# Third layer: receptance and key chunks as seven block products, decay and rate matmuls alternating on two column halves

## The chip, the cores and the metric

The kernel runs on one core of one Trainium2 chip. The metric is the device time of one execution in microseconds (us). PE is the matmul engine (TensorE) and PEld its weight loads, DVE is VectorE, ACT is ScalarE, POOL is GpSimd; SP (SyncE) issues most of the loads, and SPq is its DMA queue. L2067 is line 2067 of the kernel file.

## The reference, cut to what matters

512 tokens of width 1024 go through three layers of a mixer and a mixture of experts, all in float32. The change is in the mixer of the third layer, where six mixed inputs are made from the normalised tokens and multiplied with weights:

```python
xx = jnp.pad(x, ((0, 0), (1, 0), (0, 0)))[:, :-1] - x
xm = x[None] + xx[None] * mu[:, None, None, :]
r, k, v = jnp.einsum('nbsd,nde->nbse', xm[:3], w_rkv)
xv, xw, xa, xg = xm[2], xm[3], xm[4], xm[5]
w = -jax.nn.softplus(-(w0 + jnp.tanh(xw @ w1) @ w2)) - 0.5
a = jax.nn.sigmoid(a0 + (xa @ a1) @ a2)
g = jax.nn.sigmoid(xg @ g1) @ g2
```

`w_rkv` is three matrices of 1024 x 1024; `w1` (decay) and `a1` (rate) have 64 columns each, `g1` (gate) has 160. After this stage a recurrent scan over the tokens uses r, k, v, w and a.

## The kernel before

The program is a row of stages with a barrier of all engines between them. `norm_rkv_stage` (L1939) ends the second layer's normalisation and makes all products with `xm`; `wkv_stage` (L2141) is the scan. Work inside a stage is ordered by hand: each engine has its own instruction list and waits on semaphores of the others.

The weights come as chunks of 1024 x 512 (2 MB) through a ring of six slots; `load_chunk` (L166) loads the next one. In `norm_rkv_stage` the chunks are, from `first` on: two of v, two of r, two of k, two of the output matrix that a later stage needs. Slots `first+4` and `first+5` hold gathered expert rows until the normalisation has read them, slot `first+3` holds the three small matrices of decay, rate and gate, so these slots are filled late.

DVE makes the mixed inputs (`mix`, L1999, its instruction on L2002): eight `scalar_tensor_tensor` per name, one for each 128 rows of the width. v is mixed in four token tiles, the others over all 512 tokens. The results go to three places by turns (`buf`), so a mix waits until the products that read the place before are through: a waits for v, g for w (decay), r for a (rate).

PE takes `jobs` in order: eight of v (L2064), then w, a, g and g2 (L2055; w writes PSUM partitions 0 to 63, a 64 to 127), then sixteen of r and k (L2067). A job is eight matmuls with 512 moving columns, summed over the width in one PSUM bank; a matmul in float32 is two records in the trace. ACT copies each bank out (L2098). The stage ends when ACT has copied the last bank of k. DVE also scales the token rows (`gain_rows`, L286) after mixing w.

The second layer's stage, `norm_qkv_stage` (L1718), has the products of its chunks in another form. A chunk is cut in 2 x 2 blocks, and so are the tokens; from sums and differences of blocks, seven products of blocks give the result that eight would give directly. A product is 8 matmuls of 256 moving columns (`product_half`, its instruction on L1688). One chunk is a unit; the order is:

```python
FACTORS = {1: ("A11", "B11"), 2: ("A12", "B21"), 3: ("S4", "B22"), 4: ("A22", "T4"),
           5: ("S1", "T1"), 6: ("S2", "T2"), 7: ("S3", "T3")}
UNIT_ORDER = (1, 2, 6, 7, 5, 4, 3)
JOINS = ("C11", "U2", "U3", "C22", "U4", "C21", "C12")
```

S1 to S4 are sums of token blocks (`token_sum`, L1707) and T1 to T4 of weight blocks (`weight_sum`, L1711), each one DVE instruction of 128 x 1024. ACT copies product 1 out, and DVE adds the other products from PSUM in seven `join` steps for each unit (L1876 to L1891, 128 x 512 each).

Of the kernel before, what the change touches and what calls it, by code (L numbers as in the profile page):

```python
# [14 lines left out]
P = 128  # L15
T = 512
# [60 lines left out]
def build(nc, a, out, stop=None):  # L77
    ctx = ExitStack()
    with ctx:
# [39 lines left out]
        def slot(n):  # L119
            return ring[:, n * NK * CH:(n + 1) * NK * CH]  # L120
# [1818 lines left out]
        def norm_rkv_stage(alpha, w1, w2, slots_i):  # L1939

            first, y1, y2 = after_experts(2)
            mixes = {"v": 2, "w": 3, "a": 4, "g": 5, "r": 0, "k": 1}
            order = list(mixes)
# [8 lines left out]
            chunk_of = {"v": 0, "r": 2, "k": 4}  # L1952
            done = {"v": 8, "w": 9, "a": 10, "g2": 12, "r": 20}
            param_turned, lora_in = pe_c, rows_spread
            t0, n0, l0, d0 = param_turned.take(1), tail_bases(), loaded.total, dve_b.take(1)
            m0, e0, p0, r0 = mm.take(28), ev.take(28), mixer_params.take(16 * 8), lora_in.take(16 * 3)
            x0, c0 = dve_a.take(NT + 5), consts.take(3)
            for c in range(6):
                used[first + c] = (mm.sem, m0 + (7, 8, 16, 20, 24, 28)[c])
            with nc.Block() as block:  # L1960
                @block.sync
                def _(sp):
                    def load(dst, src):
                        sp.dma_start(dst, src).then_inc(mixer_params.sem, 16)

                    sp.wait_ge(consts.sem, c0 + 1)
                    load(param_rows[0:6 * NK, :], a["rw_mu_2"][0].rearrange("n (k p) -> (n k) p", p=P))
                    r_k = a["rw_r_k_2"][0].rearrange("h n -> (h n)")
                    for n, src in ((K_K, a["rw_k_k_2"][0]), (K_A, a["rw_k_a_2"][0]), (W0, a["rw_w0_2"][0]),
                                   (A0, a["rw_a0_2"][0]), (R_K, r_k)):  # L1970
                        load(param_rows[(6 + n) * NK:(7 + n) * NK, :], src.rearrange("(k p) -> k p", p=P))
# [12 lines left out]
                    sp.wait_ge(mixer_params.sem, p0 + 16 * 8)  # L1984

                @block.gpsimd
# [8 lines left out]
                @block.vector  # L1995
                def _(dve):
                    link = Chain(dve, dve_chain)

                    def mix(n, of):  # L1999
                        name = order[n]  # L2000
                        for k in range(NK):
                            ins = dve.scalar_tensor_tensor(buf[name][:, k, of], xx[:, k, of], mu[:, mixes[name], k:k + 1],  # L2002
                                                           xT[:, k, of], ALU.mult, ALU.add)
                        ins.then_inc(dve_a.sem, 1)

                    def mix_tile(j):
                        of = slice(j * P, (j + 1) * P)
                        if j == 0:
                            dve.wait_ge(consts.sem, c0 + 3)
                        dve.wait_ge(act_b.sem, n0["taken"] + 2 * j + 2)  # L2010
                        if j == 0:
                            dve.tensor_tensor(xx[:, :, 1:P], xT[:, :, 0:P - 1], xT[:, :, 1:P], ALU.subtract)
# [3 lines left out]
                        mix(0, of)  # L2016

                    for j in range(NT):
                        update_rows(dve, link, j, n0, y1, y2, w1, w2)
                        if j > 0:  # L2020
                            mix_tile(j - 1)
                    mix_tile(NT - 1)
                    mix(1, slice(0, T))
                    dve.wait_ge(loaded.sem, l0)
                    for j in range(NT):
                        ins = gain_rows(dve, link, j)
                    ins.then_inc(dve_b.sem, 1)
                    for n, free_after in ((2, "v"), (3, "w"), (4, "a")):
                        dve.wait_ge(mm.sem, m0 + done[free_after])
                        mix(n, slice(0, T))  # L2030
                    mix(5, slice(0, T))

                @block.tensor
                def _(pe):
# [4 lines left out]
                    for n, job in enumerate(jobs):  # L2039
                        if n >= 8:  # L2040
                            pe.wait_ge(ev.sem, e0 + n - 7)
                        bank = ps[:, n % 8, :]
                        name = job[0]
                        xm = buf[name]
                        if name == "v":
                            pe.wait_ge(dve_a.sem, x0 + job[2] + 1)
                        else:
                            pe.wait_ge(dve_a.sem, x0 + NT + order.index(name))
                        if job == "w":
                            pe.wait_ge(lora_in.sem, r0 + 16 * 3)  # L2050
                        if len(job) < 3:
                            w, o = {"w": (lora_w, bank[0:64, :]), "a": (lora_a, bank[64:128, :]), "g": (lora_g[:, :, 0:P], bank),
                                    "g2": (lora_g[:, :, P:GATE_LORA], bank[0:GATE_LORA - P, :])}[job]
                            for k in range(NK):
                                ins = pe.matmul(o, w[:, k, :], xm[:, k, :], start=(k == 0), stop=(k == NK - 1))  # L2055
                        else:
                            _, c, j = job
                            ch = first + chunk_of[name] + c
                            if j == 0:
                                wait_chunk(pe, ch)  # L2060
                            w = slot(ch % SLOTS).rearrange("p (k n) -> p k n", k=NK)
                            for k in range(NK):
                                if name == "v":
                                    ins = pe.matmul(bank, xm[:, k, j * P:(j + 1) * P], w[:, k, :],  # L2064
                                                    start=(k == 0), stop=(k == NK - 1))
                                else:
                                    ins = pe.matmul(bank, w[:, k, j * P:(j + 1) * P], xm[:, k, :],  # L2067
                                                    start=(k == 0), stop=(k == NK - 1))
                        ins.then_inc(mm.sem, 1)
                        if n < NT - 1:  # L2070
                            if n == NT - 2:
                                pe.wait_ge(consts.sem, c0 + 3)
                            turn_rows(pe, n + 1, n0)

                @block.scalar
                def _(act):
# [10 lines left out]
                    for n, job in enumerate(jobs):  # L2087
# [5 lines left out]
                            act.wait_ge(dve_b.sem, d0 + 1)  # L2093
                        else:
                            name, c, j = job
                            src, f = bank, ACT.Copy
                            dst = v3[:, j, c * CH:(c + 1) * CH] if name == "v" else (rT if name == "r" else k3)[:, 4 * c + j, :]
# [813 lines left out]
```

## Time and profile before

| | us |
|---|---|
| median of 3 runs | 2666.22 (2662.79 to 2668.34) |
| profiled execution | 2666.24 |
| its span from first to last instruction | 2664.5 |
| PE busy in it | 2294.9 (86%) |
| DVE busy | 1014.3 (38%) |
| ACT busy | 557.0 (21%) |

The profile is of one execution. A span can be read stage by stage: the stage that the change touches has its matmuls from 1553 to 1751 us, the stage with block products in the second layer from about 705 to 849 us. Starts are microseconds from the span's start.

### The profile page before, as it was taken

To read this page: it belongs to the slowest core of one execution; us is meant where nothing else is said; L and a number is where in the kernel's file an instruction comes from. 1 tells how busy PE (TensorE), PEld (TensorE's weight loads), DVE (VectorE), ACT (ScalarE), POOL (GpSimd) and SP (SyncE) were. 2 spreads that over 40 slices of the span, in tenths; PEclk is the share of its full clock that TensorE was granted. 3 is DMA by queue.
4 is the path that set the end of the run, shared out by engine and by line. 5 is a ranking of instruction groups with operands and counts; after the bars stand their busy time and mean duration, and the time that the engine had idled before them with its cause. 6 is when DMAs were issued, how large, how long until landed. Compare 5 with 4: busy or idle time off the path is not lost. (4 is left out here: it accounts for less than half of the span.)

```text
span 2664.5 us, 86585 instructions
## 1 busy us (share of the span) xinstructions
PE 2294.9 (86%) x37592; PEld 1618.5 (61%) x37593; DVE 1014.3 (38%) x2634; ACT 557.0 (21%) x1209; POOL 290.6 (11%) x487
## 2 busy tenths in 40 slices
PE   8997988788899897999767789978888988788986
PEld 4445546666687745777545543458887466566763
DVE  1206342222553844333212263046775443222323
ACT  2036211111301721111001031034342111111111
POOL 1001222222100010000000010012332100000001
PEclk9998999999999999999889889989999999899998
DMA  9602169998404008789999942000001279999996
GB/s 347 254 32 95 49 249 373 407 371 323 166 33 160 1 19 345 327 329 428 429 429 428 400 145 103 0 25 3 3 5 54 94 311 427 429 429 428 415 428 250
DMA packets 92273, 635.60 MB, mean 239 GB/s; under 512 B 22741, under 2 KB 43481, under 8 KB 58090
## 3 DMA queue, kind: packets, MB, share of 16 engines
q1 hardware_dynamic: 48272, 584.61, 53.2%
q0 software_dynamic: 12752, 29.14, 3.4%
q10 hardware_dynamic: 31114, 19.86, 2.4%
q8 instruction: 107, 1.75, 0.3%
q14 instruction: 28, 0.23, 0.0%
HBM read 588.42 MB, written 45.12 MB: 238 GB/s over the span
## 5 line engine op out<-in xcount | busy, mean ns | idle before, releaser
L1323 PE MATMUL ps<-ring,arena 128*32 128x128 f32 x13184 | 413.8, 285 | 112.8 <-DMA ring<-in_experts 72.6
L1323 PEld LDWEIGHTS ps<-ring,arena 128*32 128x32 f32 x13184 | 382.9, 115 | 156.7 <-issue 76.9
L1382 ACT ACTIVATE arena<-ps 128x64 f32<-128x64 f32 x292 | 65.5, 224 | 1080.6 <-PE ps L1323 951.5
L1534 DVE TENSOR_TENSOR arena<-arena,ps 128x64 f32<-128x64 f32 x292 | 64.7, 222 | 591.1 <-ACT arena L1382 591.1
L1334 PE MATMUL ps<-ring,arena 128*32 128x256 f32 x3296 | 205.7, 385 | 36.2 <-DVE arena L1537 22.5
L1300 PE MATMUL ps<-x_tok,arena 128*32 128x256 f32 x3456 | 212.4, 385 | 15.5 <-DVE arena L1437 8.3
L1323 PE MATMUL ps<-arena 128*32 128x128 f32 x5504 | 176.3, 287 | 46.1 <-DMA arena<-in_experts 33.6
L1323 PEld LDWEIGHTS ps<-arena 128*32 128x32 f32 x5504 | 161.9, 115 | 66.4 <-DMA arena<-in_experts 40.0
L1334 PEld LDWEIGHTS ps<-ring,arena 128*32 128x32 f32 x3296 | 107.1, 110 | 114.0 <-issue 30.6
L1273 PE MATMUL ps<-ring,arena 128*128 128x512 f32 x384 | 172.1, 604 | 3.4 <-PEq L2753 1.7
L1300 PEld LDWEIGHTS ps<-x_tok,arena 128*32 128x32 f32 x3456 | 117.8, 112 | 72.2 <-issue 22.2
L552 PE MATMUL ps<-xt_mem,ring 128*128 128x512 f32 x320 | 137.9, 593 | 0.0
L1550 DVE COPY arena<-ps 128x256 f32<-128x256 f32 x146 | 62.0, 425 | 184.7 <-DMA xybuf<-arena 97.3
L1273 PEld LDWEIGHTS ps<-ring,arena 128*128 128x128 f32 x384 | 72.9, 194 | 90.0 <-issue 89.7
L2067 PE MATMUL ps<-arena,ring 128*128 128x512 f32 x256 | 110.1, 592 | 0.0
L552 PEld LDWEIGHTS ps<-xt_mem,ring 128*128 128x128 f32 x320 | 60.6, 190 | 76.5 <-issue 76.4
L1210 POOL DMA_DIRECT2D arena<-xbuf x168 | 83.8, 499 | 197.5 <-DVE arena L1517 174.6
L1374 ACT ACT_TABLE_LOAD x73 | 93.7, 1283 | 31.0 <-DVE arena L1508 26.3
L1334 PE MATMUL ps<-xt_mem,arena 128*32 128x256 f32 x1376 | 84.8, 381 | 15.8 <-DVE arena L1537 9.1
L1517 DVE STREAM_TRANSPOSE arena<-ps 128x256 f32<-128x256 f32 x107 | 48.2, 450 | 108.6 <-PE ps L1300 104.0
L2067 PEld LDWEIGHTS ps<-arena,ring 128*128 128x128 f32 x256 | 48.6, 190 | 61.6 <-issue 61.6
L1537 DVE STREAM_TRANSPOSE arena<-arena 128x64 f32<-128x64 f32 x292 | 71.9, 246 | 10.0
(489 smaller groups left out, 3124.8 us busy)
## 6 DMA issues: line engine op xcount, KB each, us to landing
ring<-in_experts SPq DMA_DIRECT2D x165, 2048.0 KB, 21.6
arena<-in_experts SPq DMA_DIRECT2D x50, 2048.0 KB, 24.3
xt_mem<-in_experts SPq DMA_DIRECT2D x25, 2048.0 KB
ring<-in_mixer_chunks SPq DMA_DIRECT2D x24, 2048.0 KB, 13.1
xybuf<-arena ACTq DMA_DIRECT2D x602, 32.0 KB, 6.8
xybuf<-arena SPq DMA_DIRECT2D x1, 9216.0 KB, 50.8
xbuf<-arena SPq DMA_DIRECT2D x1, 9216.0 KB, 32.1
arena<-xbuf POOLq DMA_DIRECT2D x168, 32.0 KB, 6.6
```

Of the source, the lines that this page charges most:

```text
L552: ins = pe.matmul(bank, w[:, k, j * P:(j + 1) * P], xT[:, k, :], start=(k == 0), stop=(k == NK - 1))
L1210: pool.dma_start(x_in[to, b, :], xbuf[bass.ds(start, BLK), q * W:(q + 1) * W]).then_inc(s_loaded[b], 16)
L1273: ins = pe.matmul(ps[:, 2 * j + c, :], mT[:, k, j * P:(j + 1) * P], w[:, k, :], start=(k == 0), stop=(k == NK - 1))
L1300: ins = pe.matmul(ps[to, 5, 0:W], one_hot[:, j, :], x_tok[:, j, q * W:(q + 1) * W], start=(j == 0), stop=(j == NT - 1))
L1323: ins = pe.matmul(ps[at, 2 + half, 0:P], xg[:, k, :], w_gu[half][:, k, q, :], start=(k == 0), stop=(k == NK - 1))
L1334: ins = pe.matmul(ps[at, 4, 0:W], hT[:, f, :], w_d[:, f, q * W:(q + 1) * W], start=(f == 0), stop=(f == NT - 1))
L1374: act.preload_act_table(ACT.Silu)
L1382: act.activation(silu_g[:, half, :], ps[:, 2 + half, 0:HALF], ACT.Silu).then_inc(s_silu[half], 1)
L1534: dve.tensor_tensor(hidden[:, half, :], silu_g[:, half, :], ps[:, 2 + half, HALF:P], ALU.mult)\
L1537: dve.transpose(hT[:, 2 * half:2 * half + 2, :].rearrange("p f s -> p (f s)"), hidden[:, half, :])\
L1550: dve.tensor_copy(y_sb[:, b, :], ps[:, 4, 0:W]).then_inc(s_y, 1)
L2067: ins = pe.matmul(bank, w[:, k, j * P:(j + 1) * P], xm[:, k, :], start=(k == 0), stop=(k == NK - 1))
```

## The change

In `norm_rkv_stage` the chunks of r and k are made by seven block products each, with the helpers of the second layer: four units of one chunk. DVE gets 16 weight sums, 8 token sums and 28 joins, ACT four copies in place of sixteen. w and a are made by one loop in which a matmul of w (PSUM partitions 0 to 63 of one bank) and one of a (64 to 127 of the next) follow each other.

The places of the mixed inputs change: a is mixed into slot `first+4`, right after w and ahead of `gain_rows`; g takes the place of v, k goes to slot `first`, r is mixed in place over the tokens. DVE's order is now w, a, `gain_rows`, g (after v's products), the weight sums of unit 0, k, r, the token sums of r (after g2), the weight sums of unit 1, then joins and further sums. SP loads chunk `first+5` early as before, `first+4` after the products of a, `first+3` after g2 as before, and the two chunks of the output matrix, `first+7` after unit 2 and `first+6` after unit 3, where both were loaded after g2.

```diff
-            buf = {"v": k3, "w": rT, "a": k3, "g": rT, "r": k3, "k": xx}
+            a_mem, k_mem = slot((first + 4) % SLOTS), slot(first % SLOTS)
+            buf = {"v": k3, "w": rT, "a": a_mem.rearrange("p (k t) -> p k t", k=NK), "g": k3, "r": xT,
+                   "k": k_mem.rearrange("p (k t) -> p k t", k=NK)}
...
-            jobs += [(n, c, j) for n in "rk" for c in range(2) for j in range(4)]
...
+            UNITS = 4
+            made_order = [(p, u) for u in range(UNITS) for p in UNIT_ORDER]
+            join_order = [(n, u) for u in range(UNITS) for n in JOINS]
...
+            def emptied(p, u):
+                return copied(u) if p == 1 else joined(EMPTIED[p], u)
...
+            xs = [with_token_sums(buf["r"], arena[:, NK * T:2 * NK * T]), with_token_sums(buf["k"], xt_mem[:, :])]
+            sums_mem = [slot((first + 1) % SLOTS)[:, 0:3072], arena[:, 3 * NK * T:3 * NK * T + 3072]]
...
+            for c, last_use in enumerate((3, 2, 0, 1, 2, 3)):
+                used[first + c] = made(3, last_use)
...
                     sp.wait_ge(stat.sem, n0["stat"] + NT)
-                    for n in range(first + 4, first + SLOTS):
-                        load_chunk(sp, n)
+                    load_chunk(sp, first + 5)
                     sp.wait_ge(dve_b.sem, d0 + 1)
                     load(w2a2[0:64, :], a["rw_w2_2"][0])
                     load(w2a2[64:128, :], a["rw_a2_2"][0])
+                    sp.wait_ge(mm.sem, m0 + done["a"])
+                    load_chunk(sp, first + 4)
                     sp.wait_ge(mm.sem, m0 + done["g2"])
                     load_chunk(sp, first + 3)
-                    stream_mixer(sp, first + SLOTS, first + 8)
+                    stream_mixer(sp, first + SLOTS + 1, first + SLOTS + 2)
+                    stream_mixer(sp, first + SLOTS, first + SLOTS + 1)
...
+                    def weight_sums(u):
+                        wait_chunk(dve, first + 2 + u)
+                        if u >= 2:
+                            dve.wait_ge(*made(4, u - 2))
+                        weight_sum(dve, 3, w[u]).then_inc(weights_summed.sem, 1)
...
                     mix_tile(NT - 1)
-                    mix(1, slice(0, T))
+                    mix("w", slice(0, T))
+                    mix("a", slice(0, T))
                     dve.wait_ge(loaded.sem, l0)
                     for j in range(NT):
                         ins = gain_rows(dve, link, j)
                     ins.then_inc(dve_b.sem, 1)
-                    for n, free_after in ((2, "v"), (3, "w"), (4, "a")):
-                        dve.wait_ge(mm.sem, m0 + done[free_after])
-                        mix(n, slice(0, T))
-                    mix(5, slice(0, T))
+                    dve.wait_ge(mm.sem, m0 + done["v"])
+                    mix("g", slice(0, T))
+                    weight_sums(0)
+                    mix("k", slice(0, T))
+                    mix("r", slice(0, T))
+                    dve.wait_ge(mm.sem, m0 + done["g2"])
+                    dve.wait_ge(dve_a.sem, x0 + NT + mixed["r"])
+                    token_sums(0)
+                    weight_sums(1)
+                    for u in range(UNITS):
+                        for name in JOINS:
+                            join(name, u)
+                            if (name, u) == ("C21", 1):
+                                token_sums(2)
+                        if u < 2:
+                            weight_sums(u + 2)
...
+                            for k in range(NK):
+                                last = k == NK - 1
+                                w_ins = pe.matmul(bank[0:64, :], lora_w[:, k, :], xm[:, k, :], start=(k == 0), stop=last)
+                                a_ins = pe.matmul(ps[64:128, (n + 1) % 8, :], lora_a[:, k, :], buf["a"][:, k, :], start=(k == 0), stop=last)
...
+                    for u in range(UNITS):
+                        wait_chunk(pe, first + 2 + u)
+                        if u % 2 == 0:
+                            pe.wait_ge(dve_a.sem, x0 + NT + mixed["rk"[u // 2]])
+                        for p in UNIT_ORDER:
+                            if p in (6, 7, 3):
+                                pe.wait_ge(*tokens_ready({6: 2, 7: 3, 3: 4}[p], u))
+                            if p in (6, 4):
+                                pe.wait_ge(*weights_ready({6: 2, 4: 4}[p], u))
+                            n = made_order.index((p, u))
+                            if n >= 8:
+                                pe.wait_ge(*emptied(*made_order[n - 8]))
+                            else:
+                                pe.wait_ge(ev.sem, e0 + n + 5)
+                            product(pe, p, xs[u // 2], w[u], bank_of[p, u], False).then_inc(mm.sem, 1)
...
+                    for u in range(UNITS):
+                        act.wait_ge(*made(1, u))
+                        act.activation(to[u]["C22"], bank_halves(bank_of[1, u]), ACT.Copy).then_inc(ev.sem, 1)
```

## Rows read from the trace of the kernel before

**Rows 1.** The page's head: span, then busy time of each engine.

```profile
span 2664.5 us, 86585 instructions
PE 2294.9 (86%) x37592; PEld 1618.5 (61%) x37593; DVE 1014.3 (38%) x2634; ACT 557.0 (21%) x1209; POOL 290.6 (11%) x487
```

**Rows 2.** Windows: busy us of each engine, then granted clock, DMA share, GB/s.

```profile
1613.80:1640.50 26.70, 26.70 (x65) 8.62 (x64) 21.46 (x32) 4.95 (x6) 0.00 (x0) 1.00 0.00 0
1640.50:1750.70 110.20, 110.14 (x257) 48.56 (x256) 0.00 (x0) 9.57 (x17) 0.00 (x0) 1.00 0.14 57
775.90:848.60 72.70, 72.68 (x337) 63.65 (x335) 28.29 (x33) 3.08 (x4) 1.17 (x2) 1.00 0.32 118
```

**Rows 3.** Timeline of PE, third layer: start, us, line, tile, count.

```profile
1579.40 34.50 PE L2064 MATMUL ps<-ring,arena 128*128 128x512 f32 x80
1613.83 26.74 PE L2055 MATMUL ps<-arena,ring 128*64 128x512 f32 x64
1640.50 110.13 PE L2067 MATMUL ps<-arena,ring 128*128 128x512 f32 x256
```

**Rows 4.** Timeline of ACT, same stage; in brackets idle time and releaser.

```profile
1613.94 0.60 ACT L2098 ACTIVATE arena<-ps 128x512 f32<-128x512 f32 x1 [6.27 <-PE ps L2064]
...
1620.95 0.59 ACT L2098 ACTIVATE rows<-ps 64x512 f32<-64x512 f32 x1 [5.11 <-PE ps L2055]
1626.56 0.59 ACT L2098 ACTIVATE rows<-ps 64x512 f32<-64x512 f32 x1 [5.02 <-PE ps L2055]
...
1633.63 0.60 ACT L2098 ACTIVATE rows<-ps 128x512 f32<-128x512 f32 x1 [5.17 <-PE ps L2055]
1640.61 0.59 ACT L2098 ACTIVATE small<-ps 32x512 f32<-32x512 f32 x1 [6.39 <-PE ps L2055]
...
1750.68 0.60 ACT L2098 ACTIVATE arena<-ps 128x512 f32<-128x512 f32 x1 [6.27 <-PE ps L2067]
```

**Rows 5.** Timeline of DVE, same stage: mixes, and the last of eight row scalings.

```profile
1583.36 7.49 DVE L2002 SCALAR_TENSOR_TENSOR arena<-arena,xt_mem 128x128 f32<-128x128 f32 x16
...
1599.21 1.23 DVE L289 TENSOR_TENSOR x_tok<-x_tok,rows 128x1024 f32<-128x1024 f32 x1
1613.94 5.39 DVE L2002 SCALAR_TENSOR_TENSOR arena<-arena,xt_mem 128x512 f32<-128x512 f32 x8 [13.51 <-PE ps L2064]
...
1626.57 10.69 DVE L2002 SCALAR_TENSOR_TENSOR arena<-arena,xt_mem 128x512 f32<-128x512 f32 x16 [0.23 <-PE ps L2055]
```

**Rows 6.** Windows of L2055 alone: PE records in flight (x), PEld, clock.

```profile
1619.40:1620.40 1.00, 1.00 (x7) 0.41 (x6) 1.00 0.00 0
1622.00:1623.00 1.00, 1.00 (x4) 0.34 (x3) 1.00 0.00 0
```

**Rows 7.** Timeline of PE, second layer, units of seven products.

```profile
800.07 7.07 PE L1688 MATMUL ps<-xt_mem,ring 128*128 128x256 f32 x32
...
824.25 7.07 PE L1688 MATMUL ps<-xt_mem,ring 128*128 128x256 f32 x32
...
844.96 3.62 PE L1688 MATMUL ps<-arena,ring 128*128 128x256 f32 x16
```

**Rows 8.** Timeline of DVE, second layer: a token sum, four weight sums, last join.

```profile
719.37 1.23 DVE L1707 TENSOR_TENSOR arena<-xt_mem 128x1024 f32<-128x1024 f32 x1 [0.68 <-ACT xt_mem L282]
...
800.88 4.87 DVE L1711 TENSOR_TENSOR ring<-ring 128x1024 f32<-128x1024 f32 x4
...
848.62 0.69 DVE L1891 TENSOR_TENSOR arena<-ps,arena 128x512 f32<-128x512 f32 x1 [2.77 <-PE ps L1688]
```

**Rows 9.** Loads: SP's issue after g2; a chunk's landing; windows before it.

```profile
1640.61 1.28 SPq L167 DMA_DIRECT2D ring<-in_mixer_chunks  x3
...
ring<-in_mixer_chunks SPq DMA_DIRECT2D x1, 2048.0 KB, 9.0
...
1620.00:1640.50 20.50, 20.50 (x51) 6.48 (x47) 16.08 (x24) 3.07 (x4) 0.00 (x0) 1.00 0.00 0
```

**Rows 10.** Timeline of POOL: first instruction of the scan's stage.

```profile
1751.54 0.53 POOL L2290 MEMSET arena<- 128x512 f32 x1 [208.74 <-POOLq L1960]
```

More of the change, by code:

```diff
@@ L1957, in norm_rkv_stage, with made, joined, copied @@
             x0, c0 = dve_a.take(NT + 5), consts.take(3)
-            for c in range(6):
-                used[first + c] = (mm.sem, m0 + (7, 8, 16, 20, 24, 28)[c])
+            def made(p, u):
+                return mm.sem, m0 + 12 + made_order.index((p, u)) + 1
+            def joined(name, u):
+                return combined.sem, cb0 + join_order.index((name, u)) + 1
+            def copied(u):
+                return ev.sem, e0 + 12 + u + 1
+            def emptied(p, u):
+                return copied(u) if p == 1 else joined(EMPTIED[p], u)
@@ new lines, in weights_ready, with tokens_ready @@
+            def weights_ready(n, u):
+                return weights_summed.sem, ws0 + 4 * u + (3, 1, 2, 4).index(n) + 1
+            def tokens_ready(n, u):
+                return tokens_summed.sem, ts0 + 4 * (u // 2) + n
+            xs = [with_token_sums(buf["r"], arena[:, NK * T:2 * NK * T]), with_token_sums(buf["k"], xt_mem[:, :])]
+            sums_mem = [slot((first + 1) % SLOTS)[:, 0:3072], arena[:, 3 * NK * T:3 * NK * T + 3072]]
+            w = [with_weight_sums(slot((first + 2 + u) % SLOTS).rearrange("p (k n) -> p k n", k=NK), sums_mem[u % 2]) for u in range(UNITS)]
@@ L1960, in norm_rkv_stage @@
+            to = [result_blocks((rT, k3)[u // 2][:, 4 * (u % 2):4 * (u % 2) + 4, :], False) for u in range(UNITS)]
+            bank_of = {job: (12 + n) % 8 for n, job in enumerate(made_order)}
+            for c, last_use in enumerate((3, 2, 0, 1, 2, 3)):
+                used[first + c] = made(3, last_use)
             with nc.Block() as block:
@@ L1997, in _, with mix @@
                     link = Chain(dve, dve_chain)
-                    def mix(n, of):
-                        name = order[n]
+                    def mix(name, of):
                         for k in range(NK):
@@ L2015, in mix_tile @@
                             link(dve.tensor_tensor(xx[:, :, of], xT[:, :, j * P - 1:(j + 1) * P - 1], xT[:, :, of], ALU.subtract))
-                        mix(0, of)
+                        mix("v", of)
                     for j in range(NT):
@@ new lines, in join @@
+                    def join(name, u):
+                        c = to[u]
+                        p = {"C11": 2, "U2": 6, "U3": 7, "C22": 5, "U4": 5, "C21": 4, "C12": 3}[name]
+                        bank = bank_halves(bank_of[p, u])
+                        dve.wait_ge(*made(p, u))
+                        if name == "C11":
+                            dve.wait_ge(*copied(u))
+                            ins = dve.tensor_tensor(c["C11"], bank, c["C22"], ALU.add)
+                        if name == "U2":
+                            ins = dve.tensor_tensor(c["C12"], bank, c["C22"], ALU.add)
+                        if name == "U3":
+                            dve.wait_ge(*joined("U2", u))
+                            ins = dve.tensor_tensor(c["C21"], bank, c["C12"], ALU.add)
+                        if name == "C22":
+                            dve.wait_ge(*joined("U3", u))
+                            ins = dve.tensor_tensor(c["C22"], bank, c["C21"], ALU.add)
+                        if name == "U4":
+                            ins = dve.tensor_tensor(c["C12"], bank, c["C12"], ALU.add)
+                        if name == "C21":
+                            ins = dve.tensor_tensor(c["C21"], c["C21"], bank, ALU.subtract)
+                        if name == "C12":
+                            dve.wait_ge(*joined("U4", u))
+                            ins = dve.tensor_tensor(c["C12"], bank, c["C12"], ALU.add)
+                        ins.then_inc(combined.sem, 1)
@@ L2047, in _ @@
                         else:
-                            pe.wait_ge(dve_a.sem, x0 + NT + order.index(name))
+                            pe.wait_ge(dve_a.sem, x0 + NT + mixed[name])
                         if job == "w":
                             pe.wait_ge(lora_in.sem, r0 + 16 * 3)
-                        if len(job) < 3:
-                            w, o = {"w": (lora_w, bank[0:64, :]), "a": (lora_a, bank[64:128, :]), "g": (lora_g[:, :, 0:P], bank),
-                                    "g2": (lora_g[:, :, P:GATE_LORA], bank[0:GATE_LORA - P, :])}[job]
+                            pe.wait_ge(dve_a.sem, x0 + NT + mixed["a"])
@@ new lines, in _ @@
+                            w_ins.then_inc(mm.sem, 1)
+                            ins = a_ins
+                        elif job == "a":
+                            continue
+                        elif len(job) < 3:
+                            lw, o = {"g": (lora_g[:, :, 0:P], bank), "g2": (lora_g[:, :, P:GATE_LORA], bank[0:GATE_LORA - P, :])}[job]
+                            for k in range(NK):
+                                ins = pe.matmul(o, lw[:, k, :], xm[:, k, :], start=(k == 0), stop=(k == NK - 1))
@@ L2056, in _ @@
                         else:
                             _, c, j = job
-                            ch = first + chunk_of[name] + c
                             if j == 0:
-                                wait_chunk(pe, ch)
-                            w = slot(ch % SLOTS).rearrange("p (k n) -> p k n", k=NK)
+                                wait_chunk(pe, first + c)
+                            vw = slot((first + c) % SLOTS).rearrange("p (k n) -> p k n", k=NK)
                             for k in range(NK):
[L2063 to L2068, printed above, removed]
+                                ins = pe.matmul(bank, xm[:, k, j * P:(j + 1) * P], vw[:, k, :], start=(k == 0), stop=(k == NK - 1))
```

26 lines of the change are left out of this document (19 added, 7 removed).

## The prediction

> **What bounds the kernel now.** The page comes first: PE is busy for 86% of a span of 2664.5 us, DVE for 38% [rows 1]. That is a mean over stages, and the chain of waits on the page covers little more than the program's last piece, so it says nothing of a stage in the middle. The windows of the stage do: between 1613.8 and 1750.7 us PE has no idle time to speak of, at a granted clock of 1.00, its upper level of 2.4 GHz [rows 2]. There the time is the sum of the matmuls. The timeline of PE gives its parts: v until 1613.83, decay, rate and gate 26.7 us, r and k 110.13 us [rows 3]. ACT ends the stage: it copies a bank out within 0.6 us of each job and the last at 1750.68 to 1751.28 [rows 4]; the scan's stage begins at 1751.54, 0.26 us later [rows 10]. DVE stands idle for most of this time [rows 2, 5]. So whatever PE saves here is saved in full, as long as DVE, which gets the work in exchange, stays behind PE.
>
> **r and k.** Removed are sixteen jobs, 110.13 us. Added are four units of seven products. The trace holds the same units with the same helpers in the second layer: they start at 800.07 and 824.25, so one takes 24.18 us, and the last runs from 824.25 to 844.96 + 3.62 = 848.58, 24.33 us with its tail [rows 7]. Four in a row take 3 x 24.18 + 24.33 = 96.87 us, 13.26 us less. The bounds: exactly 7/8 of the old time would be 96.4 us (0.5 better); a unit that is not shorter at all would give nothing of the 13.26. I take 96.87: weight loads are busy for 63.65 of 72.7 us there, against 48.56 of 110.2 in the old form, and still PE is never idle [rows 2], so the doubled number of weight loads has its cover, and its price is already in the 24.18.
>
> **Decay and rate.** w takes 7.01 us (eviction at 1613.94 to eviction at 1620.95), but a only 5.61, though it is as long; g takes 7.07 and g2 6.98 [rows 4]. The reason is in the windows: a's mix ended at 1613.94 + 5.39 = 1619.33 [rows 5], and from then on seven records of L2055 are in flight within a microsecond, where four are when a runs alone [rows 6]. So a ran beside the end of w, on the other column half, and each half kept its pace: the overlap from about 1619.5 to 1620.9 is what a was short by. Now a's mix is made 5.39 us after that of w, ahead of the row scalings, at about 1596 us, and both are there long before v ends. I expect the pair to be done in about the time of one. Bounds: 7.0 us, and 14.0 (twice w) if the halves run in turn. If records were issued strictly in program order, a would trail by one record, 6.87 / 16 = 0.43 us; I take half of this, 7.2 us.
>
> The Trainium skill speaks against it: "TensorE: Matmul & The Clock Gate", Part 3 (packing small matmuls), says that a weight load overlaps running matmuls only when its row group differs, and that matmuls keep program order; two column halves share all their rows. By that rule the pair would gain little, and the sum would be that of the second rival below. The rows of this trace show overlap between column halves, so I go by them.
>
> **When r starts.** Two things must be there. PE: 1613.94 + 7.2 + 7.07 + 6.98 = 1635.2, less the 0.11 us by which PE's next start at 1640.50 preceded the eviction at 1640.61 [rows 3, 4], so 1635.1. DVE: the mix of g begins at 1613.94 when v is done, as that of a did, 5.39; the weight sums of unit 0, 4.87; k and r, 10.69 [rows 5, 8]: 1634.9. They nearly meet, so a faster pair would bring only 0.2 us more. r starts 5.4 us earlier than at 1640.50. The place of a and k in ring slots costs DVE nothing that the rows show: operands and sizes of a mix are the same.
>
> **What is hidden.** In unit 0 products 1 and 2 need no sums; product 6 is due at 1635.1 + 7 = 1642.1. The token sums start after g2 at 1635.2, 1.23 each [rows 8], four by 1640.1: covered with 4 us left for the second, the one due first. Chunk `first+3` is issued by SP after g2, alone on an empty queue; one chunk landed 9.0 us after its issue, when another was queued behind it [rows 9], so it is there at 1644. DVE waits for it, does 4.87 us of weight sums until 1649, and behind this wait stand the joins of unit 0, whose first product is ready at 1642. PE comes to the chunk at 1659.3 and needs the bank of that first join only at 1662.7: 15 us of cover for the chunk, 13 for the join. After that a unit costs DVE 4.87 + 7 x 0.69 = 9.7 us, in units 1 and 2 at most 4.9 more, out of 24.18. k's token sums wait for product 4 of unit 1, end at about 1685.7 and are first needed at 1690.4 (the second of the four lies at 1683.2). The row scalings end 5.4 us later, at 1605.8 instead of 1600.44, and release ACT's copy of w, due at 1621, and two small loads that the next stage reads. ACT loses twelve copies that cost nothing: it is idle 6.27 us before each [rows 4]. If all this cover were gone, the sums for one unit (up to 9.8 us) would stand on PE's path.
>
> **The end.** PE ends at 1635.1 + 96.87 = 1731.97. The last join begins 0.04 us after the last matmul and takes 0.69 [rows 7, 8]: 1732.70, against 1751.28 [rows 4]. SP issues one load after the last product, 1.28 / 3 = 0.43 us [rows 9], which the join covers. Saved: 5.4 + 13.26 - 0.1 = 18.6 us. The chunk `first+6` now travels at the start of the scan's stage, ahead of that stage's three loads on SP's queue. What they bring (scale, offset and gate rows) is used from the scan's third turn on, so I cost this at nothing; its price, if something early waited on it, is one landing, 9.0 us.
>
> The profiled execution took 2666.24, 1.74 us more than its span, and lies 0.02 us from the median of the runs. 2666.24 - 18.6 = 2647.7 us, -0.7%. Differences below 0.2% (5.3 us) can hardly be told from no change with this kernel.
>
> **Rivals.**
> 1. A wait at the scan's start: `first+6` delays its loads by up to 9.0 us. For it: the queue is SP's only one. Against: nothing in the first turns names these loads. Time up to 2656.7, middle 2652.
> 2. The halves run in turn. For it: the program asks for strict alternation, which this trace has not shown (there a's list followed w's). Against: rows 6. The pair takes 14.0, r starts at 1641.9, the time is 2654.5.
> 3. The change doesn't do what it says: a unit takes as long as the old chunk, 27.5 us, because sums or banks hold PE up. Only the 5.4 us at the front stay, 2660.9, just at the bound of no change. Against: rows 7 show four units with no gap.
> 4. Slower: chunk `first+3` comes late. PE stands at unit 1 until it lands, and then about 2 us more, since weight sums (4.87) and join (0.69) must run within the 3.5 us of product 1. Its cover ends 24 us after the issue; it eats the whole gain at 41 us, and makes the kernel slower by over 0.2% from 46 us on, some five times the 9.0 us of the row. Time then 2672 or more.
>
> **How the numbers follow.** Forecast 0.77, its own range 2644.5 to 2650.5 (0.5 us of the products, 0.4 of the pair, 0.5 of the tail, and the 2.8 us by which runs of one kernel differ from their median). Rival 1 0.06, rival 2 0.10, rival 3 0.04, rival 4 0.03. Two in ten left out allows 2644 to 2655: it takes in rival 2 and most of rival 1. Faster by over 0.2%: forecast, rivals 1 and 2, 0.93. Within 0.2%: rival 3, 0.04. Slower: rival 4, 0.03.
>
> **What would show it.** Right: evictions of w and a at 1621 within 0.5 us of each other; r's first product at 1635; four units of 24.2 us at clock 1.00 with no idle time above 0.5 us in PE; the scan's stage from 1732.9. Wrong: a's eviction at 1628 (rival 2); PE idle before product 6 of unit 0 or 2, waiting for token sums; PE idle before unit 1, waiting for a load; a granted clock below 1.00 in the products; a first turn of the scan that is longer than before.

## The result and the profile after

The changed kernel took 2640.45 us, the median of four runs (2635.92 to 2643.31), against 2664.51 for four runs of the kernel before in the same comparison: a ratio of 0.9909, 95% interval 0.9887 to 0.9931. It is faster, as forecast, but by 24 us and not 18.6, and 2640.45 lies below the range, which began at 2644.

The profiled execution took 2639.65 us, its span is 2638.0. First the timeline of PE in the touched stage: start, duration, line, tile, count.

```profile
1547.33 8.62 PE L2159 MATMUL ps<-ring,arena 128*128 128x512 f32 x16 [6.71 <-DVE arena L2031]
...
1572.14 34.50 PE L2159 MATMUL ps<-ring,arena 128*128 128x512 f32 x80
1606.57 0.64 PE L2143 MATMUL ps<-arena,ring 128*64 128x512 f32 x1
1606.58 0.64 PE L2144 MATMUL ps<-ring 128*64 128x512 f32 x1
...
1613.59 14.12 PE L2152 MATMUL ps<-arena,ring 128*128 128x512 f32 x32
1627.64 7.17 PE L1688 MATMUL ps<-xt_mem,ring 128*128 128x256 f32 x32
...
1651.92 7.07 PE L1688 MATMUL ps<-xt_mem,ring 128*128 128x256 f32 x32
...
1720.98 3.62 PE L1688 MATMUL ps<-xt_mem,ring 128*128 128x256 f32 x16
```

Decay (L2143) and rate (L2144) start 0.01 us apart and go on in step. v ends at 1606.57 where it ended at 1613.83 [rows 3]: everything up to there, untouched by the change, is already 7.26 us earlier. The stage itself starts 5.64 us earlier (1525.69 against 1531.33), and most of the other 1.62 us is v's first job, 8.62 us here and 10.19 in the kernel before. From v's end the numbers are those of the prediction: r starts 21.07 us later (21.27 forecast), the four units take 1720.98 + 3.62 - 1627.64 = 96.96 us (96.87 forecast).

The timeline of ACT and of DVE around it, and the first instruction of the scan's stage on POOL:

```profile
1606.68 0.60 ACT L2203 ACTIVATE arena<-ps 128x512 f32<-128x512 f32 x1 [6.27 <-PE ps L2159]
...
1613.69 1.21 ACT L2203 ACTIVATE rows<-ps 64x512 f32<-64x512 f32 x2 [5.11 <-PE ps L2144]
...
1627.75 0.59 ACT L2203 ACTIVATE small<-ps 32x512 f32<-32x512 f32 x1 [6.39 <-PE ps L2152]
```

```profile
1606.68 5.39 DVE L2031 SCALAR_TENSOR_TENSOR arena<-arena,xt_mem 128x512 f32<-128x512 f32 x8 [8.20 <-PE ps L2159]
...
1622.08 5.38 DVE L2031 SCALAR_TENSOR_TENSOR xt_mem<-arena,xt_mem 128x512 f32<-128x512 f32 x8
1627.75 1.23 DVE L1707 TENSOR_TENSOR arena<-xt_mem 128x1024 f32<-128x1024 f32 x1 [0.29 <-PE ps L2152]
...
1636.83 1.23 DVE L1711 TENSOR_TENSOR arena<-ring 128x1024 f32<-128x1024 f32 x1 [4.33 <-DMA ring<-in_mixer_chunks]
...
1724.64 0.69 DVE L2094 TENSOR_TENSOR arena<-ps,arena 128x512 f32<-128x512 f32 x1 [2.77 <-PE ps L1688]
```

```profile
1725.61 0.53 POOL L2398 MEMSET arena<- 128x512 f32 x1 [188.50 <-POOLq L1988]
```

Decay and rate are evicted together, 7.01 us after v. r's mix ends at 1627.46, PE is through with g2 at about 1627.64: they nearly meet, as worked out. DVE waits 4.33 us for the late chunk and no PE instruction waits for it. Windows of the two stretches, busy time of PE, PEld, DVE, ACT, POOL, then clock, DMA share and GB/s:

```profile
1606.60:1627.60 21.00, 21.00 (x65) 6.82 (x64) 20.71 (x28) 4.94 (x6) 0.00 (x0) 1.00 0.27 100
1627.60:1724.60 97.00, 97.00 (x449) 85.04 (x448) 41.51 (x47) 2.98 (x5) 0.00 (x0) 1.00 0.12 44
```

PE has no idle time at a clock of 1.00, with DVE busy for 41.51 of 97 us behind it. From v's end to the scan's stage it is 119.04 us, against 1751.54 - 1613.83 = 137.71 before [rows 3, 10]: 18.67 us less. Behind the scan's start the two traces differ by 0.6 us. The question for the experiments is where the other 5 us come from, and whether each part is worth what the sum gave it.

### The profile page after: what moved, and what is told of

The parts are those of the page before. It is cut to its first block and busy times, and to the rows that moved or that the text cites. A ratio compares the mean times of both kernels' runs of the same rounds, so it can differ in the third digit from the quotient of the medians.

```text
span 2638.0 us, 87033 instructions
## 1 busy us (share of the span) xinstructions
PE 2273.6 (86%) x37784; PEld 1652.5 (63%) x37785; DVE 1061.3 (40%) x2686; ACT 549.8 (21%) x1197; POOL 290.6 (11%) x487
## 5 line engine op out<-in xcount | busy, mean ns | idle before, releaser
L1323 PE MATMUL ps<-ring,arena 128*32 128x128 f32 x13184 | 410.7, 284 | 111.3 <-DMA ring<-in_experts 73.8
L1323 PEld LDWEIGHTS ps<-ring,arena 128*32 128x32 f32 x13184 | 380.8, 115 | 154.7 <-issue 74.2
L1323 PE MATMUL ps<-arena 128*32 128x128 f32 x5504 | 174.4, 286 | 48.3 <-DMA arena<-in_experts 36.3
L1323 PEld LDWEIGHTS ps<-arena 128*32 128x32 f32 x5504 | 161.4, 115 | 67.5 <-DMA arena<-in_experts 42.3
L1688 PE MATMUL ps<-xt_mem,ring 128*128 128x256 f32 x352 | 78.4, 379 | 0.0
L1537 DVE STREAM_TRANSPOSE arena<-arena 128x64 f32<-128x64 f32 x292 | 71.8, 246 | 10.2 <-DVE arena L1534 0.2
L1334 PEld LDWEIGHTS ps<-xt_mem,arena 128*32 128x32 f32 x1376 | 43.7, 111 | 49.8 <-issue 11.7
```

The costliest lines, as they stand in the source:

```text
L1323: ins = pe.matmul(ps[at, 2 + half, 0:P], xg[:, k, :], w_gu[half][:, k, q, :], start=(k == 0), stop=(k == NK - 1))
L1334: ins = pe.matmul(ps[at, 4, 0:W], hT[:, f, :], w_d[:, f, q * W:(q + 1) * W], start=(f == 0), stop=(f == NT - 1))
L1537: dve.transpose(hT[:, 2 * half:2 * half + 2, :].rearrange("p f s -> p (f s)"), hidden[:, half, :])\
L1688: ins = pe.matmul(ps[:, bank, half * HT:(half + 1) * HT], lhs, rhs, start=(k == 0), stop=(k == 3))
```

## The experiments

Theory S: the change is worth the 18.7 us of its stage, and the rest is what untouched stages vary by. Theory C: the change makes untouched stages faster too. Theory L came up on the way: any edit gives a program an offset of some us in stages that it doesn't touch.

**The changed kernel again** (no edit).

> The changed kernel again. In its first trace the scan's stage begins 119.04 us after the end of v's products, against 137.71 before: 18.67 us less, as the sum said; but the stage itself began 5.64 us earlier (1525.69 against 1531.33), and v took 1.6 us less because its first products had the low clock for a shorter time. Theory S: only the 18.7 us belong to the change; the rest is what untouched stages vary by from one execution to the next. Then this run is about 18.7 us faster than the kernel before (ratio 0.993), the distance from v's end to the scan is again 119.0, and the start of the stage lies anywhere between about 1525 and 1532. Theory C: the changed program is faster outside the stage too, in every execution (other places in memory, other instruction loads): ratio 0.991, start of the stage at 1525.7 within 1 us.

2641.65 against 2664.92 us, ratio 0.992 (0.9904 to 0.9936); 119.03 us from v's end to the scan's stage, which now began at 1527.2, half a microsecond beyond the range that theory C named. Neither theory is excluded: 18.7 us is a ratio of 0.9930, inside the interval; the centre is still lower.

**The kernel before again** (no edit).

> The kernel before, timed against itself. Theory S: a ratio of 1.000 within about 0.002, and a start of the third layer's stage that is not 1531.3 again but differs by some us, while v's end to the scan's stage is 137.7 within 0.2. Theory C: the start of the stage is again 1531.3 within 1 us.

2664.93 against 2664.92 us, ratio 1.0001 (0.9991 to 1.0011); 137.71 us again, and the stage's start at 1531.7. So the comparison itself shows no bias. The start within 1 us of 1531.3 is what theory C asked for; two traces of each kernel are too few to decide.

**Decay and rate listed in turn.**

```diff
-                            for k in range(NK):
-                                last = k == NK - 1
-                                w_ins = pe.matmul(bank[0:64, :], lora_w[:, k, :], xm[:, k, :], start=(k == 0), stop=last)
-                                a_ins = pe.matmul(ps[64:128, (n + 1) % 8, :], lora_a[:, k, :], buf["a"][:, k, :], ...
-                            w_ins.then_inc(mm.sem, 1)
+                            for k in range(NK):
+                                w_ins = pe.matmul(bank[0:64, :], ...)
+                            w_ins.then_inc(mm.sem, 1)
+                            for k in range(NK):
+                                a_ins = pe.matmul(ps[64:128, (n + 1) % 8, :], ...)
```

> The changed kernel, but the eight matmuls of decay are listed ahead of the eight of rate. Theory O (PE runs the two column halves beside each other as soon as both have what they need, whatever the order in the list): evictions of w and a within 1 us of each other, v's end to the scan's stage 119.0 to 119.5 us. Rival T (the list's alternation is what makes them overlap; listed in turn they run in turn): a's eviction 6.5 to 7 us after w's, 125.6 to 126.0 us from v's end to the scan.

124.23 us from v's end to the scan, 5.19 more than in the changed kernel; 2649.99 us, ratio 0.9946 (0.993 to 0.9962). Its timeline of PE:

```profile
1617.00 5.79 PE L2142 MATMUL ps<-arena,ring 128*64 128x512 f32 x13
1622.21 0.64 PE L2145 MATMUL ps<-ring 128*64 128x512 f32 x1
1622.63 0.59 PE L2142 MATMUL ps<-arena,ring 128*64 128x512 f32 x1
...
1623.49 0.59 PE L2142 MATMUL ps<-arena,ring 128*64 128x512 f32 x1
1623.54 5.74 PE L2145 MATMUL ps<-ring 128*64 128x512 f32 x13
```

Rate's operands were ready long before, and still its first record (L2145) starts only with the thirteenth of decay's sixteen. Theory O falls: what is listed behind is reached only when four records ahead of it are left. Rival T's 125.6 to 126.0 us do not come either, as these four still overlap. The alternation in the list is what is worth the 5.2 us, not the early mix alone.

**One part alone: direct chunks** of r and k in the new order, with the alternation (the units, sums and joins taken out, the sixteen jobs put back).

```diff
-            for u in range(UNITS): ... product(pe, p, xs[u // 2], w[u], bank_of[p, u], False).then_inc(mm.sem, 1)
+            jobs += [(name, c, j) for name in "rk" for c in range(2) for j in range(4)]
```

> One part alone: the new places and order of the mixes and the alternation of decay and rate, but r and k as sixteen direct jobs of the old form, without sums and joins. By the sum of the prediction: r starts 21.1 us after v's end (1627.64 - 1606.57 in the changed kernel), then 110.13 us, then the eviction: 132.3 us from v's end to the scan, 5.4 less than before, ratio 0.998. If the seven products are worth more or less than 13.3 us in place (bank or sum waits hidden in the difference), the figure moves by that.

132.10 us: 5.61 less than before, and 13.06 more than with the products. Here r and k take 110.13 us again (1636.18 to 1691.21 + 55.10 = 1746.31):

```profile
1636.18 55.20 PE L2080 MATMUL ps<-xt_mem,ring 128*128 128x512 f32 x128
1691.21 55.10 PE L2080 MATMUL ps<-ring 128*128 128x512 f32 x128
```

The median was 2661.26, ratio 0.9988 (0.9978 to 0.9997); the stage alone would give 0.9979. That 5.61 and 13.06 add up to 18.67 is so by construction; what the run shows is that the new order alone has the size that the sum gave it (5.4), and the products what is left (13.06 for 13.26 less 0.1 at the end).

**A late chunk.** The load of `first+3` is issued only after the last product of unit 0.

```diff
-                    sp.wait_ge(mm.sem, m0 + done["g2"])
+                    sp.wait_ge(*made(3, 0))
                     load_chunk(sp, first + 3)
```

> The changed kernel, with the load of chunk first+3 issued only after the last product of unit 0 instead of after g2. The cover by the prediction: PE wants the chunk 24 us after r's start, the load then takes 9.0 us, and after the chunk DVE's weight sums (4.87) and first join (0.69) must run within the 3.45 us of product 1. Expected: PE idle about 9.0 us before unit 1 and about 2.1 us before its second product, 130.1 us from v's end to the scan's stage instead of 119.0. If the cover were larger than worked out (PE not needing the join so soon), 128.0; if other loads were in the way, more than 131.

129.24 us, 10.20 more (a single run, 2648.20 us). In the timeline of PE the products of unit 0 end at 1652.69 + 3.62 = 1656.31, and then:

```profile
1663.86 9.56 PE L1688 MATMUL ps<-xt_mem,ring 128*128 128x256 f32 x32 [7.56 <-DMA ring<-in_mixer_chunks]
1673.25 7.07 PE L1688 MATMUL ps<-arena 128*128 128x256 f32 x32
```

The chunk came 7.5 us after its issue (1656.34 to the first weight sum at 1663.84) and not 9.0. The first two products took 9.56 us where they take 7.07: 2.5 us more, 2.1 expected, but not for the reason expected. PE has no further idle time in them. Windows of the idle time, of the first records behind it and of the others, columns as above:

```profile
1656.30:1663.86 7.56, 0.01 (x1) 0.00 (x0) 0.02 (x1) 0.00 (x0) 0.00 (x0) 0.64 0.75 277
1663.86:1668.70 4.84, 4.84 (x11) 3.88 (x12) 4.77 (x5) 0.00 (x0) 0.00 (x0) 0.50 0.00 0
1668.70:1673.25 4.55, 4.55 (x22) 4.00 (x21) 4.34 (x9) 0.60 (x1) 0.00 (x0) 1.00 0.01 4
```

The clock fell in the idle time, and the first eleven records ran at 0.50, the level of 1.2 GHz, in 4.84 us; at 1.00 twice as many fit into 4.55 us. The 2.5 us are this low clock. The wait behind the chunk (weight sums, then the join that frees a bank) does not show: the second product begins at 1663.86 + 9.56 - 3.62 = 1669.80, straight behind the first. In the kernel its bank is freed by ACT's copy of product 1 of unit 0 (`emptied`); the first join frees the bank of the third product. So the wait for the chunk is shown, the fourth rival's 2 us behind it are not, and that 2.5 came near 2.1 is luck. In the changed kernel as it is the chunk is in use at 1636.83 and PE wants it at 1651.92: 15 us of cover, the figure of the prediction.

**Fillers ahead of v**, against the low clock of v's first job.

```diff
                     pe.transpose(ps[:, 7, 0:P], param_rows, ident).then_inc(param_turned.sem, 1)
+                    for _ in range(7):
+                        pe.matmul(ps[:, 5, :], ident, cst[:, 0:4 * P], start=True, stop=True)
```

> The changed kernel, with seven matmuls of no use (one constant by others, into a bank that is written afresh before it is read) in the 6.7 us in which PE waits for the first mix of v. In six traces the first job of v then took 8.6 to 10.2 us at a low granted clock, the others 7.03. If the idle time is what lowers the clock, the first job takes 7.0 and v ends 1.6 to 3.2 us earlier after the stage's start; ratio to the changed kernel 0.999. If the fillers delay the first job instead, v starts later than 21.6 us after the stage's start, by up to 6 us.

The first job is at full speed (timeline, then a window of that stretch; the third line is the window of the first job in the changed kernel):

```profile
1553.88 7.13 PE L2161 MATMUL ps<-ring,arena 128*128 128x512 f32 x16 [0.69 <-DVE arena L2031]
```

```profile
1553.90:1560.90 7.00, 7.00 (x17) 3.12 (x18) 3.90 (x5) 0.00 (x0) 0.00 (x0) 1.00 0.00 0
1547.30:1555.80 8.50, 8.47 (x17) 3.75 (x18) 3.95 (x5) 0.00 (x0) 0.00 (x0) 0.82 0.00 0
```

v ends 79.7 us after the stage's start (1611.63 - 1531.9), in the twelve other traces 80.8 to 82.8. From v's end it is 119.04 us again. But the time was 2645.78, ratio 0.9925 (0.9912 to 0.9939): no better than the changed kernel, although its stage is shorter. That speaks for an offset elsewhere (its scan, measured as below, took 408.2 us, the longest of all traces), and the version is no proven gain.

**Rate first**, a harmless swap within the alternating loop (in seven of eight steps the matmul of `lora_a` stands ahead of that of `lora_w`).

> The changed kernel with one harmless swap: in seven of the eight steps the matmul of rate stands before that of decay. v's end to the scan must stay 119.0. The changed kernel's median was 2640.5 and 2641.7 in two sessions, some 5 us less than its stage explains, and with decay and rate listed in turn 1.3 us more than its stage explains. Theory L (each program carries an offset of some us in untouched stages, that changes with any edit): a median anywhere between 2639 and 2649. Theory C (the change itself makes untouched stages faster): again 2641 within 1.5. Theory S (chance alone): near 2646.

119.04 us; the stage began at 1530.6; 2644.74 us, ratio 0.9918 (0.9905 to 0.9932): 20.9 us, between what theory S and theory C expect, and too near to either to decide; theory L's range, 2639 to 2649, holds both.

**The kernel before, padded** with instructions in idle time.

```diff
                     mix(5, slice(0, T))
+                    for _ in range(64):
+                        link(dve.tensor_scalar(mean_var[:, 0, 2:3], mean_var[:, 0, 2:3], 1.0, None, ALU.mult))
```

> The kernel before, with 64 DVE instructions of one element each (a value times one, read by nothing) in the 113 us in which DVE stands idle behind the last mix of the third layer. v's end to the scan must stay 137.7. Theory L: the median differs from 2664.9 by some us in either direction although no stage has more to do. Theories C and S: 2664.9 within 1.5.

137.70 us; 2662.85 against 2665.62, ratio 0.9993 (0.9984 to 1.0002): 2.8 us less for a program with more to do, on the edge of its interval.

**The changed kernel, padded** in the same way, 24 instructions behind `gain_rows`.

> The changed kernel with 24 DVE instructions of one element (a value times one, read by nothing; 4.5 us) in the 8.2 us in which DVE waits for v's products. v's end to the scan must stay 119.0. Theory L (an offset that changes with any edit): a difference to the kernel before that is not 23.5 but nearer to 18.7, as with rate listed first (20.9) and with the fillers (19.8, where the stage explains 20.5 to 21). Theory C: again 23.5 within 1.5.

119.04 us; the stage began at 1535.6; 2644.24 against 2663.43, ratio 0.9925 (0.991 to 0.9939). That is 19.2 us, as theory L would have it, and theory S too; it speaks against theory C alone.

**The changed kernel a third time** (no edit).

> The changed kernel a third time. In two sessions it was 24.1 and 23.3 us faster than the kernel before, where its stage explains 18.7; both of its traces reached the stage at 1525.7 and 1527.2 us, where the kernel before, and other variants of either, came at 1528.0 to 1535.7. If this belongs to the program (theory L or C), the difference is again 22 to 25 us and the stage begins before 1529; if it was chance, the difference is 18 to 21 us.

119.03 us; 2643.15 against 2663.43, ratio 0.9927 (0.9911 to 0.9942): 20.3 us, 19.5 by the means, on the side of chance, and within 1.1 us of the padded form above, so these two can't be told apart. Its stage began at 1528.3, on the other side (before 1529), so the two signs disagree.

**Groups of two.**

```diff
+                            for g in range(0, NK, 2):
+                                for k in (g, g + 1): w_ins = pe.matmul(bank[0:64, :], ...)
+                                for k in (g, g + 1): a_ins = pe.matmul(ps[64:128, (n + 1) % 8, :], ...)
```

> The changed kernel, with decay and rate listed in groups of two matmuls (two of decay, two of rate, and so on). Listed in groups of eight, rate began only when decay had three or four records left. If PE looks ahead by that many records whatever they are, a group of two (four records) is almost within its reach: most of the overlap stays and the pair takes 7.0 to 9 us. If each change of the column half costs a wait until the earlier records are through, about 12 us.

All of the overlap stays: rate's first record starts 0.02 us after decay's, both are evicted together at 1620.69, 7.1 us after v's end at 1613.57, and the scan comes after 119.09 us (a single run, 2644.04 us).

```profile
1620.69 1.21 ACT L2204 ACTIVATE rows<-ps 64x512 f32<-64x512 f32 x2 [5.11 <-PE ps L2143]
```

Four records of the other half in between are within PE's reach; sixteen are not.

## Why the prediction was right in the stage and wrong in its range

**r and k.** Right: 96.96 us for 96.87. Taking a unit from a stage that already ran it gave the price with sums, joins, weight loads and bank waits in it.

**Decay and rate.** The size was right (7.01 for 7.2; the half record added for strict order was not needed), and the second rival, halves in turn, did not come. The reading "a's mix ended at 1619.33, and from then on seven records are in flight" holds: the number of L2055's records in flight in the kernel before rises from one to three between 1619.40 and 1619.50, 0.1 us behind the mix (instants; x is the number in flight).

```profile
1619.40:1619.40 0.00, 0.00 (x1) 0.00 (x0) 1.00 0.00 0
1619.50:1619.50 0.00, 0.00 (x3) 0.00 (x3) 1.00 0.00 0
```

What the row could not show is the list. Listed in turn with everything ready, rate began 1622.21 - 1617.00 = 5.21 us after decay; in the kernel before that would have been 1613.83 + 5.21 = 1619.04, only 0.3 us ahead of the mix. Two limits lay side by side there. By the early mix alone, which the prediction gave as its reason, no more than four records would overlap; that the list must bring the halves together was not in it. Rival 2 took the alternation for a risk, and it was the condition.

One rule of the Trainium skill spoke against the change ("TensorE: Matmul & The Clock Gate", Part 3: weight loads overlap running matmuls only across row groups, and matmuls keep program order). The traces do not agree: 16 + 16 records of two column halves took 7.0 us, the time of one, and listed in turn rate's first record starts at 1622.21, ahead of decay's last at 1623.49.

**Hidden work and the end.** Right: start of r, 15 us of cover, the joins behind PE, the tail (the scan 0.28 us after the last join). One reading was off: PE "needs the bank of that first join" not with the second product of unit 1 but with its third, 3.45 us later, so the join had more cover than the 13 us, and the fourth rival's 2 us had no ground. The first rival, a wait at the scan's start, did not show: the scan's first matmul comes 1729.28 - 1725.61 = 3.67 us after its first instruction, as before [rows 10] (1755.21 - 1751.54). The third is excluded by the units.

But one sign that the prediction named for being wrong did come: the first turn of the scan is longer. The scan's first matmuls, L2310 (L2418 in the changed kernel), come again for the second turn 1776.77 - 1751.54 = 25.23 us after the stage's first instruction in the kernel before, and 1751.99 - 1725.61 = 26.38 us in the changed one. Two lines of PE's timeline (64 matmuls ahead of the second turn, and its first) and the window of the first line's stretch, the kernel before:

```profile
1774.47 2.08 PE L2367 MATMUL ps<-ring 64*64 64x64 f32 x64 [1.00 <-DVE ring L2631]
1776.77 1.16 PE L2310 MATMUL ps<-rows,arena 64*128 64x128 f32 x16 [0.21 <-POOL arena L2244]
1774.47:1776.55 2.08, 2.08 (x64) 1.94 (x64) 1.98 (x6) 0.60 (x1) 2.08 (x6) 1.00 0.03 8
```

The changed kernel:

```profile
1748.54 3.52 PE L2475 MATMUL ps<-ring 64*64 64x64 f32 x64 [0.99 <-DVE ring L2739]
1751.99 1.16 PE L2418 MATMUL ps<-rows,arena 64*128 64x128 f32 x16
1748.54:1752.06 3.52, 3.52 (x66) 3.45 (x66) 2.62 (x6) 0.60 (x1) 3.20 (x7) 0.54 0.00 0
```

The 64 matmuls are the same in both and stand behind the same wait, but they ran at a clock of 0.54 in place of 1.00. All seven traces with 119.0 to 119.1 us have this longer turn (26.37 to 26.54 us), the other six do not (24.65 to 25.23). Two of these six, with decay and rate in turn and with the late chunk, have the same load at the scan's start, so the load is not what makes it. What keeps the clock low for longer was not tested. The sum of the prediction had no term for it.

**The miss.** The measured 2640.45 is 7.2 us under 2647.7. 1.7 us of it is the base: the sum was made against 2666.24, and the kernel before has a median of 2664.51 in the comparison. The other 5.4 us lie outside the stretch from v's end to the scan, which had its 18.7 us in all three traces of the changed kernel. The step that failed is the range: "the 2.8 us by which runs of one kernel differ from their median" (half the spread of three runs of the kernel before) was all it allowed for untouched work. The mechanism stood; this term was too small: the runs showed 5.4 us in this comparison and 3.5 over three, and the start of the touched stage alone moved by 10 us. These are the places, in rows of ACT's first table load of the second and third layer's stages (the second number is the start of the touched stage). The kernel before:

```profile
L236 ACT ACT_TABLE_LOAD  x2: 1283/1283/1283, 680.2 to 1531.3; - x2
```

The changed kernel:

```profile
L236 ACT ACT_TABLE_LOAD  x2: 1283/1283/1283, 678.9 to 1525.7; - x2
```

The changed kernel, padded:

```profile
L236 ACT ACT_TABLE_LOAD  x2: 1283/1283/1283, 683.9 to 1535.6; - x2
```

PE's instructions up to there are the same in all thirteen traces, and it took 1525.7 to 1535.7 us. Most of this spread arises where PE works on the experts (L1323): from its first matmul there to its last it took 282.6 to 288.8 us in the first layer and 481.9 to 485.8 in the second. The shortest of the first layer, the changed kernel's third trace, and the longest, decay and rate in turn:

```profile
L1323 PE MATMUL ps<-ring,arena x3712: 269/273/423, 389.8 to 672.3; 128*32 128x128 f32 x196
L1323 PE MATMUL ps<-ring,arena x3712: 269/273/422, 389.6 to 678.4; 128*32 128x128 f32 x196
```

A second place is behind the scan's start. From there to PE's last filler matmuls, at the head of the third experts' stage, it took 401.8 to 408.2 us; in the seven traces above 405 the clock fell for some us in the scan's later part, in those below 404.2 it did not. Windows of 30 us that begin 300 us into the scan's stage, first the changed kernel, then its repetition (406.4 and 403.8 us):

```profile
2025.61:2055.61 30.00, 27.27 (x118) 11.73 (x117) 14.53 (x23) 5.38 (x10) 12.55 (x11) 0.89 0.67 261
```

```profile
2028.50:2058.50 30.00, 26.45 (x123) 11.44 (x123) 14.17 (x23) 5.27 (x10) 13.45 (x12) 1.00 0.67 262
```

**How much of the 5 us is chance.** Of the ten timed comparisons every interval holds the ratio that the stage alone would give (0.9930 for the changed kernel, its swap and its padded form; about 0.992 with the fillers; 0.9949 in turn; 0.9979 direct; 1.0000 for the two forms of before), so theory S explains each by itself. Together they don't fit it: the changed kernel's 16 runs have a mean of 2642.4 against 2664.6 for the 38 runs of before beside them, 22.2 us, by the runs' spread with 1.8 to either side (95%, if the runs count as independent), and 18.7 lies outside. The swapped and the padded form (11 runs, 26 of before) give 20.6 us with 1.6 to either side: that is above 18.7 too, and can't be told from 22.2, so the times don't separate theory L from theory C. By the start of the stage theory C is not borne out: with all its parts in place, the swapped, the padded and the grouped form reached it at 1530.6 to 1535.6, like the kernel before, where the changed kernel came at 1525.7, 1527.2 and 1528.3; but the late chunk's single trace came at 1528.0. So some 3.5 us, and about 1 us more if the longer first turn is counted, came on top of the stage in that program; what in it would do that was not found and stays open. Shown are 18.7 us in the stage, in all three traces of each kernel.

## What to carry to other kernels

When a stage has no idle time on one engine, its sum can be had to a few tenths of a us from the same instructions elsewhere in the trace; the rest of a long program can move by more than that, so a forecast of the whole needs a range for the untouched stages, from the spread of several runs and not from one trace. Seven block products for eight pay where PE is the bound and the vector engine is idle: here 41.5 us of vector work for 13.1 us. Two matmuls of 64 columns belong next to each other in the list, not one list behind the other.

## What the runs showed of the hardware that was not expected

PE ran matmuls of two column halves beside each other at no loss (32 records in 7.0 us, 16 in 7.0), but only if at most a few records of the other half stand between: with four between, all overlapped; with sixteen, only the last four did. The granted clock fell in 6.7 us without matmuls ahead of v's first job: that job took 8.6 to 10.2 us in twelve traces, in the changed kernel's first at a mean clock of 0.82, part of it at the lower level of 1.2 GHz, and 7.13 with seven useless matmuls in the gap and a clock of 1.00. A load that came too late cost its 7.56 us of waiting and 2.5 us more, in which PE ran at a clock of 0.50. And the same instructions up to the touched stage ended up to 10 us apart from one program and execution to the next.
